# Eight conditioning units loaded and multiplied between the units of the first projection, and the last two behind the odd mixer's output product

## The chip, the cores and the metric

The kernel runs on one core of a Trainium2 chip. A core has a matrix engine (TensorE, PE in the rows; its weight loads are PEld), a vector engine (DVE), a scalar engine (ACT), GpSimd (POOL) and a queue engine (SyncE, SP) which here only issues transfers. Each engine works through its own instructions in order and waits for the others by semaphores. The metric is device microseconds (us) from start to end of the program.

## What is computed

Two layers of a streaming encoder, on 256 tokens of width 1024. Of each layer's conditioning, six rows of 1024 values come from one vector times a weight matrix of 1024 x 6144:

```python
c_act = jax.nn.silu(c)
mod = c_act @ cond_w[layer] + cond_b[layer]
sh_m, sc_m, g_m, sh_f, sc_f, g_f = jnp.split(mod, 6, axis=-1)
h = x * (1.0 + sc_m) + sh_m
y = even_mixer(h, ...) if layer % 2 == 0 else retention_mixer(h, ...)
x = layer_norm(ALPHA * x + g_m * y, ...)
h = x * (1.0 + sc_f) + sh_f
y = swiglu(h, ...) if layer % 2 == 0 else moe_swiglu(h, ...)
x = layer_norm(ALPHA * x + g_f * y, ...)
```

The even mixer begins with a projection `h @ w_in`; its first 1536 columns go through a causal convolution of width 4 and a SiLU and become q, k and v of a gated delta rule, of which q and k are divided by their length (`l2_normalize`); further columns are a gate z and q, k, v of a sliding-window attention. Then come the delta rule in chunks of 64 tokens, the attention and an output projection. The odd mixer is a retention over four heads with an output projection. The last part sends each token to two of eight experts.

## The kernel before

**Units and the ring.** All weights before the experts stream through a ring of three slots (`ring`) in units of 512 columns, 2 MB each (the unit `("ev_in", 5)` is 1 MB). The list of `stream_units()` is the order in which SP issues the loads, and unit n goes to slot n modulo 3. SP waits (`slot_read`) before it issues a load until the unit that had the slot before was read: for a conditioning unit that is when TensorE has multiplied it (`cond_used`), for the others when all four parts of it have been split. Before the change the list is: four conditioning units (two rows of 512 for each of shift and scale of the first step, `FIRST_COND`), the projection's units `ev_in` 0, 1, 2, 5, 4, 3, the other twenty conditioning units, `ev_out`, and so on to `od_out`; the experts' units follow it in a loop of their own.

**Splitting.** A product in float32 is made of three products in fp32r. Each unit is cut into four parts; ACT writes the high half of a part to `w_part` (line 1309), DVE the low half (line 1642), in three buffers, so that a part's high half can be written once TensorE has finished the part three before it (`part_read`). TensorE then does three products per pair of operands (lines 751 to 753). A unit of `ev_in` 0 to 2 (conv channels) is 96 products of 256 columns, a unit 4 or 3 is 48 of 512 columns, unit 5 is 48 of 256 columns.

**Conditioning.** `cond_rows()` (line 730) multiplies one conditioning unit, unsplit: 16 instructions in the trace, 512 columns wide, with `zc` as the small operand. The rows of a batch (`COND_BATCHES`) pile up in one PSUM bank, number 7; after the batch's last unit the bias is added (line 735) and ACT copies the bank to `acc` (`cond_kept`, line 1322). `cond(l, u)` (line 746) then spreads one row of it over the partitions and ACT copies it to `mod`. The calls of `cond_rows` stand by hand between the steps of TensorE's program: one unit behind `ev_in` 4, two behind `ev_in` 3, seventeen spread through the mixer up to its last product.

**The stretch in question.** TensorE projects units 0, 1, 2, 5, 4, 3; ACT copies the first three's results to `conv_x` (line 1291); DVE runs the convolution of each unit of channels in one block of 16 instructions (lines 1781 and 1783), between splits. Behind the projection follow: SiLU and squares on ACT (1363, 1366), their sums on TensorE (`l2`, 847), the square root on ACT (1370), the diagonal of it on DVE (1814), its spreading on TensorE (`l2_row`, 862), the decay rows (`g_row`, 854; `b_row`, 866; `g_after`, 870), and on DVE the scaling by `l2_row` (1819), the rotary step (1831), the decay matrices (1839 to 1853), the products with tokens (1859 to 1870) and the start `Y` of the inverse (1873), which TensorE turns (`xt`, 895). Six levels of an inverse follow (918), with the attention in between, then the chunk steps (998, 1004), the mixer's output (1019, 1021) and its turn (763). ACT's and DVE's orders are written by hand too. `psum_plan(pe_order())` gives each product its bank.

**The end of the odd mixer.** TensorE ends `od_out`, spreads the two rows `END_COND[2]` (line 746), turns the normalised tokens (763) and computes the router (`narrow`, 751 to 753). DVE and ACT do residual, moments and normalisation meanwhile (1673 to 1719, 1421, 1426).

## Time and profile before

| | us |
|---|---|
| median of 3 runs | 1715.4 (1714.05 to 1716.75) |
| the profiled execution | 1719.67 |
| its span, first to last instruction | 1717.8 |
| TensorE busy in it | 1614.4 (94%) |
| DVE busy | 1290.3 (75%) |
| ACT busy | 1008.5 (59%) |
| mean granted TensorE clock | 0.976 |

Busy time is a sum over the whole span, which has stages with different limits. The rows further down are from views of the same execution: a timeline (each row a run of equal instructions, with its start), windows (busy time of each engine in a stretch), waits, and the chain of work that ended last. Matmul ends are modelled, so that for TensorE the distance from one start to the next is the cost, not the duration printed.

### The profile page before, as it was taken

Reading aid. Unit: us, or ns where it says so; the run is one execution under the profiler, and the core shown is the slowest. Engines: PE = TensorE matmul, PEld = TensorE weight load, DVE = VectorE, ACT = ScalarE, POOL = GpSimd, SP = SyncE. Lnnn points to the kernel's source line nnn. Section 1 sums busy time; section 2 is a strip of 40 time slices with the busy share of each in tenths; the row PEclk is TensorE's granted clock in tenths of the full one; section 3 lists DMA queues with packets and bytes.
Section 4 is the critical chain, followed back from the end, with each engine's and each line's share of the span. In section 5 each row is a group of like instructions: output and inputs, shape, how many; then the busy total and the mean of one; then the engine's idle time right before and its main releaser. Section 6 shows DMA issues by size and latency. Waiting matters only on the chain.

```text
span 1717.8 us, 20079 instructions
## 1 busy us (share of the span) xinstructions
PE 1614.4 (94%) x7810; PEld 1291.7 (75%) x7810; DVE 1290.3 (75%) x1176; ACT 1008.5 (59%) x867; POOL 103.6 (6%) x78
## 2 busy tenths in 40 slices
PE   4887999999989999789999999999999999999996
PEld 1772776788868777568888888888888888888875
DVE  1573737665467665778888899899898888898987
ACT  0432225444444444357777777777777777777775
POOL 0000402020001000220000000000000000000004
PEclk8999999999999999889999999999999999999998
DMA  9349686875445444469999999999999999999994
GB/s 328 137 153 384 247 305 210 280 234 195 155 153 193 154 147 171 147 239 388 388 385 388 370 387 384 373 388 381 366 390 378 386 389 369 388 380 365 389 376 159
DMA packets 234370, 515.33 MB, mean 300 GB/s; under 512 B 8936, under 2 KB 40960, under 8 KB 234176
## 3 DMA queue, kind: packets, MB, share of 16 engines
q1 hardware_dynamic: 228272, 491.99, 78.6%
q10 hardware_dynamic: 2992, 11.79, 1.9%
q0 software_dynamic: 3008, 10.20, 1.9%
q8 instruction: 65, 1.06, 0.3%
q14 instruction: 33, 0.27, 0.0%
HBM read 507.15 MB, written 13.11 MB: 303 GB/s over the span
## 4 chain that ended last, share of the span: by engine, by line
PE 86%; DVE 7%; DMA 3%; issue 2%; ACT 2%; POOL 0%; POOLq 0%; DVEq 0%; SPq 0%
PE bank L751 25%; PE bank L753 25%; PE bank L752 25%; DMA ring<-in_cond_w 3%; PE bank L730 2%; PE bank L918 2%; PE bank L1182 1%; PE bank L746 1%; DVE arena L1783 1%; DVE w_part L1642 1%; ACT w_part L1309 1%; PE bank L1164 0%; DVE w_lo L1653 0%; PE bank L1173 0%; PE bank L763 0%
## 5 line engine op out<-in xcount | busy, mean ns | idle before, releaser
L1653 DVE TENSOR_TENSOR w_lo<-ring,w_hi 128x2048 fp32r<-128x2048 f32 x336 | 764.6, 2289 | 104.4 <-ACT w_hi L1538 102.6
L1538 ACT ACTIVATE w_hi<-ring 128x2048 fp32r<-128x2048 f32 x334 | 640.5, 1918 | 195.2 <-PE bank L753 190.4
L751 PE MATMUL bank<-w_lo,heT_hi 128*128 128x512 f32 x896 | 353.7, 395 | 3.8 <-DVE w_lo L1653 2.3
L753 PE MATMUL bank<-w_hi,heT_hi 128*128 128x512 f32 x896 | 349.7, 390 | 0.0
L752 PE MATMUL bank<-w_hi,heT_lo 128*128 128x512 f32 x896 | 349.0, 389 | 0.0
L1642 DVE TENSOR_TENSOR w_part<-ring,w_part 128x1024 fp32r<-128x1024 f32 (+1 forms) x162 | 200.6, 1249 | 179.4 <-ACT w_part L1309 175.3
L1309 ACT ACTIVATE w_part<-ring 128x1024 fp32r<-128x1024 f32 (+1 forms) x162 | 168.9, 1049 | 234.3 <-PE bank L753 228.8
L751 PEld LDWEIGHTS bank<-w_lo,heT_hi 128*128 128x128 f32 x896 | 168.3, 188 | 39.0 <-issue 5.9
L753 PEld LDWEIGHTS bank<-w_hi,heT_hi 128*128 128x128 f32 x896 | 168.2, 188 | 35.8
L751 PE MATMUL bank<-w_part,hT_hi 128*128 128x512 f32 (+1 forms) x448 | 178.9, 399 | 16.6 <-DVE w_part L1642 11.6
L752 PEld LDWEIGHTS bank<-w_hi,heT_lo 128*128 128x128 f32 x896 | 168.4, 188 | 33.7
L751 PE MATMUL bank<-w_lo,eT_hi 128*128 128x512 f32 x448 | 175.8, 393 | 0.0
L753 PE MATMUL bank<-w_part,hT_hi 128*128 128x512 f32 (+1 forms) x448 | 174.9, 390 | 0.0
L752 PE MATMUL bank<-w_part,hT_lo 128*128 128x512 f32 (+1 forms) x448 | 174.8, 390 | 0.0
L753 PE MATMUL bank<-w_hi,eT_hi 128*128 128x512 f32 x448 | 174.6, 390 | 0.0
L752 PE MATMUL bank<-w_hi,eT_lo 128*128 128x512 f32 x448 | 174.4, 389 | 0.0
L751 PEld LDWEIGHTS bank<-w_part,hT_hi 128*128 128x128 f32 x448 | 85.8, 191 | 39.2 <-DVE w_part L1642 14.4
L753 PEld LDWEIGHTS bank<-w_part,hT_hi 128*128 128x128 f32 x448 | 85.6, 191 | 17.6
L752 PEld LDWEIGHTS bank<-w_part,hT_lo 128*128 128x128 f32 x448 | 85.7, 191 | 16.9 <-issue 0.7
L753 PEld LDWEIGHTS bank<-w_hi,eT_hi 128*128 128x128 f32 x448 | 84.1, 188 | 17.7
L752 PEld LDWEIGHTS bank<-w_hi,eT_lo 128*128 128x128 f32 x448 | 84.2, 188 | 17.2
L751 PEld LDWEIGHTS bank<-w_lo,eT_hi 128*128 128x128 f32 x448 | 84.1, 188 | 16.9
(341 smaller groups left out, 1541.4 us busy)
## 6 DMA issues: line engine op xcount, KB each, us to landing
ring<-in_moe_w_up SPq DMA_DIRECT2D x224, 1024.0 KB, 8.6
ring<-in_moe_w_down SPq DMA_DIRECT2D x112, 1024.0 KB, 7.6
ring<-in_cond_w SPq DMA_DIRECT2D x24, 2048.0 KB, 10.9
ring<-in_ffn_w_up SPq DMA_DIRECT2D x22, 1024.0 KB, 9.0
ring<-in_od_w_in SPq DMA_DIRECT2D x8, 2048.0 KB, 7.8
ring<-in_ev_w_in SPq DMA_DIRECT2D x5, 2048.0 KB, 12.4
ring<-in_ffn_w_down SPq DMA_DIRECT2D x5, 2048.0 KB, 7.6
ring<-in_od_w_in SPq DMA_DIRECT2D x8, 1024.0 KB, 7.7
```

Source lines behind the costliest of these rows:

```text
L730: last = mm(bank[32 * j:32 * j + 32, :], zc[:, k, 31 - col:63 - col], w[:, k], start=(l, u) == COND_BATCHES[b][0] and k < 4, stop=False)
L746: mm(bank[:], cond_row[:, col:col + 1].broadcast_to([P, P]), acc[:, b % 2], start=True, stop=True) \
L751: mm(bank, lhs[0], rhs[1], start=start, stop=False)
L752: mm(bank, lhs[1], rhs[0], start=False, stop=False)
L753: return mm(bank, lhs[0], rhs[0], start=False, stop=stop)
L918: last = mm(bank[:, h * P:(h + 1) * P], lhs[:, n], rhs[:, n], start=True, stop=True)
L1182: last = nc.tensor.transpose(bank[:, j * P:(j + 1) * P], e_a[:, j * P:(j + 1) * P], ident)
L1309: f(part_buffer(key, 0), slot_part(act, key), ACT.Copy).then_inc(S["w_hi"], 1)
L1538: f(w_hi[:, n % 3], half_landed(act, it, u, half), ACT.Copy) \
L1642: tt(part_buffer(key, 1), slot_part(dve, key), part_buffer(key, 0).bitcast(F32), ALU.subtract).then_inc(S["w_lo"], 1)
L1653: tt(w_lo[:, buf], at, w_hi[:, buf].bitcast(F32), ALU.subtract).then_inc(S["w_lo"], 1)
L1783: last = stt(conv_y[:, ch], conv_x[:, ch, j:j + SEQ], w, conv_y[:, ch], ALU.mult, ALU.add)
```

## The change

**The stream.** Conditioning units (0,4) to (0,11) are put between the units of `ev_in`; ten follow the projection; the last two, (1,10) and (1,11), come behind `od_out`. `COND_BATCHES` is cut anew, with a fourth batch of two units, which has no bank of its own.

**TensorE.** One `cond_rows` stands behind each of `ev_in` 0, 1, 2 and 5, two behind 4, two behind 3: eight where three were. The sums of squares (`norms`) go in the middle of `ev_in` 4, the spreading of the norms (`norm_rows`) in the middle of `ev_in` 3. One call at the inverse's level 5 goes, and the last two units before the mixer's turn go; two are multiplied behind `od_out`.

**ACT and DVE.** The convolution's four taps are put one by one between splits; the gates and their logarithm go to the front, before the convolution; SiLU and squares of q and k go between the splits of `ev_in` 5 and 4. The normalisation's diagonal goes between the splits of `ev_in` 3. ACT spreads the last two rows after the turn.

**Buffers.** `norm` and `zc` get memory of their own (they shared it with the low halves of the turned tokens and with `mod`), and the scratch for software DMA is set to 4096 bytes.

```diff
-COND_BATCHES = (tuple((0, u) for u in FIRST_COND), tuple((0, u) for u in range(4, N_COND)) + tuple((1, u) for u in range(3)),
-                tuple((1, u) for u in range(3, N_COND)))
+COND_BATCHES = (tuple((0, u) for u in FIRST_COND), tuple((0, u) for u in range(4, N_COND)) + tuple((1, u) for u in range(5)),
+                tuple((1, u) for u in range(5, 10)), ((1, 10), (1, 11)))
+ROWS_BATCHES = 3
...
-    order = c(0, *FIRST_COND) + e(0, 1, 2, 5, 4, 3) + c(0, *range(4, N_COND)) + c(1, *range(N_COND))
+    order = c(0, *FIRST_COND) + e(0) + c(0, 4) + e(1) + c(0, 5) + e(2) + c(0, 6) + e(5) + c(0, 7)
+    order += e(4) + c(0, 8, 9) + e(3) + c(0, 10, 11) + c(1, *range(10))
...
-    order += [("od_out", i) for i in range(4)]
+    order += [("od_out", i) for i in range(4)] + c(1, 10, 11)
...
-        norm = arena[:, LO_AT:LO_AT + 2048]
+        norm = sb("norm", [P, 2048])[:]
...
-        zc = mod[:, 11 * 512:11 * 512 + KC * 63].rearrange("p (k m) -> p k m", k=KC)
+        zc = sb("zc", [P, KC * 63])[:].rearrange("p (k m) -> p k m", k=KC)
...
                     if j < 3:
                         last.then_inc(S["piece_used"], 1)
+                cond_rows()
...
             project(("ev_in", 5), 0, 256)
-            project(("ev_in", 4), 0)
             cond_rows()
-            project(("ev_in", 3), 0)
+            project(("ev_in", 4), 0, second=norms, second_at=(2, 0))
             cond_rows(2)
-
-            pe.wait_ge(S["squared"], 1)
-            bank, full = to_fill(pe, "l2")
...
-            cond_rows()
+            project(("ev_in", 3), 0, second=norm_rows, second_at=(2, 0))
+            cond_rows(2)
 
             pe.wait_ge(S["g_rhs"], 1)
...
-            cond_rows()
-
-            for i in range(4):
-                if i == 2:
-                    cond_rows(2)
-                pe.wait_ge(S["l2_diag"], i // 2 + 1)
...
-                if l % 2:
+                if l in (1, 3):
                     cond_rows()
...
-            cond_rows(len(cond_order) - rows_next[0])
+            cond_rows(len(cond_order) - 2 - rows_next[0])
...
             down("od_out", (yT_hi, yT_lo), 4, RH * RV // P, od_between)
+            cond_rows(2)
             for key in END_COND[2]:
                 cond(*key)
...
+            split_to(part_no["ev_in", 5, 0] + 1)
+            gate_rows(0, "q_act")
+            split_to(part_no["ev_in", 5, 1] + 1)
+            square_rows(0, "q_act")
+            split_to(part_no["ev_in", 5, 2] + 1)
+            rows(2)
+            split_to(part_no["ev_in", 4, 0] + 1)
+            gate_rows(1, "k_act")
...
+                    if stage == 2 and t == 0:
+                        cond_kept(3)
...
+            for i, parts in enumerate((((1, 3), (2, 0), (2, 1), (2, 2)), ((2, 3), (5, 0), (5, 1), (5, 2)),
+                                       ((5, 3), (4, 0), (4, 1), (4, 2)))):
+                for j, (u, n) in enumerate(parts):
+                    split_part(u, n)
+                    conv(i, j)
+            split_part(4, 3)
+            split_part(3, 0)
...
-    nc = bacc.Bacc("TRN2", target_bir_lowering=False, num_devices=1)
+    nc = bacc.Bacc("TRN2", target_bir_lowering=False, num_devices=1, dynamic_dma_scratch_size=4096)
```

SP's order of loads from the first `ev_in` unit on, with what each waits for, before (`cond_used`: a conditioning unit multiplied; `w_lo`: a projection unit split):

```order
7 L642 DMA ring<-in_ev_w_in 128x8x512 [waits cond_used] x3
8 L642 DMA ring<-in_ev_w_in 128x8x256 [waits w_lo]
9 L642 DMA ring<-in_ev_w_in 128x8x512 [waits w_lo] x2
10 L642 DMA ring<-in_cond_w 128x8x512 [waits w_lo] x3
11 L642 DMA ring<-in_cond_w 128x8x512 [waits cond_used] x17
```

and after:

```order
7 L644 DMA ring<-in_ev_w_in 128x8x512 [waits cond_used]
8 L644 DMA ring<-in_cond_w 128x8x512 [waits cond_used]
9 L644 DMA ring<-in_ev_w_in 128x8x512 [waits cond_used]
10 L644 DMA ring<-in_cond_w 128x8x512 [waits w_lo]
11 L644 DMA ring<-in_ev_w_in 128x8x512 [waits cond_used]
12 L644 DMA ring<-in_cond_w 128x8x512 [waits w_lo]
13 L644 DMA ring<-in_ev_w_in 128x8x256 [waits cond_used]
14 L644 DMA ring<-in_cond_w 128x8x512 [waits w_lo]
15 L644 DMA ring<-in_ev_w_in 128x8x512 [waits cond_used]
16 L644 DMA ring<-in_cond_w 128x8x512 [waits w_lo]
```

The loads of `ev_in` 2, 5 and 4 now each wait until TensorE has multiplied a conditioning unit that stands between the projection's units.

TensorE behind the projection's last unit, before (L730 conditioning products, L847 `l2`, L854 `g_row`, L862 `l2_row`, L866 `b_row`):

```order
471 L730 MATMUL bank7<-ring,mod 32x512 x16
472 L847 MATMUL bank2<-cst,arena 128x1 x16
473 L730 MATMUL bank7<-ring,mod 32x512 x8
474 L854 MATMUL bank3<-arena,cst 128x512
475 L854 MATMUL bank4<-arena,cst 128x512
476 L730 MATMUL bank7<-ring,mod 32x512 x8
477 L862 MATMUL bank5<-arena,cst 128x512
478 L862 MATMUL bank6<-arena,cst 128x512
479 L730 MATMUL bank7<-ring,mod 32x512 x16
```

and after, at the same place:

```order
480 L732 MATMUL bank7<-ring,zc 32x512 x16
481 L867 MATMUL bank0<-arena,cst 128x512
482 L867 MATMUL bank1<-arena,cst 128x512
483 L871 MATMUL bank2<-arena,cst 128x512
484 L871 MATMUL bank3<-arena,cst 128x512
485 L732 MATMUL bank7<-ring,zc 32x512 x8
486 L875 MATMUL bank4<-small,cst 128x8
```

The sums and the spreading of the norms have gone up into the projection, and `g_row` (now L867) follows two conditioning units directly.

DVE around the second block of the convolution, before (L1642 low halves, L1781 and L1783 the taps):

```order
36 L1642 TENSOR_TENSOR w_part<-ring,w_part 128x2x256 x3
37 L1781 TENSOR_SCALAR arena<-arena,small 128x256 x4
38 L1783 SCALAR_TENSOR_TENSOR arena<-arena,small 128x256 x12
39 L1642 TENSOR_TENSOR w_part<-ring,w_part 128x2x256
```

and after:

```order
59 L1837 TENSOR_SCALAR arena<-arena,small 128x256 x4
60 L1670 TENSOR_TENSOR w_part<-ring,w_part 128x2x256
61 L1839 SCALAR_TENSOR_TENSOR arena<-arena,small 128x256 x4
62 L1670 TENSOR_TENSOR w_part<-ring,w_part 128x2x256
63 L1839 SCALAR_TENSOR_TENSOR arena<-arena,small 128x256 x4
64 L1670 TENSOR_TENSOR w_part<-ring,w_part 128x2x256
65 L1839 SCALAR_TENSOR_TENSOR arena<-arena,small 128x256 x4
```

No split stands behind more than one tap of the convolution.

## Rows read from the trace of the kernel before

**Rows 1.** The page, busy tenths in 40 slices of 43 us.
```profile
DMA  9349686875445444469999999999999999999994
```

**Rows 2.** TensorE's waits, 58 to 300 us: line, releaser, us in total, times, longest.
```profile
PE bank L730 <- DMA ring<-in_cond_w: 8.2, 4, 3.5
PE bank L751 <- DVE w_part L1642: 5.4, 3, 3.9
```

**Rows 3.** Windows: length, busy us (instructions) of PE, PEld, DVE, ACT, POOL, PEclk, DMA, GB/s.
```profile
130.00:150.00 20.00, 16.86 (x114) 8.09 (x112) 5.27 (x6) 9.95 (x12) 0.00 (x0) 1.00 1.05 389
717.00:731.00 14.00, 8.74 (x40) 6.01 (x40) 11.47 (x17) 5.60 (x8) 0.41 (x1) 0.54 0.01 3
```

**Rows 4.** Timeline of TensorE, projection and conditioning: start, us, instruction, idle before it.
```profile
59.36 0.28 PE L753 MATMUL bank<-hT_hi,w_part 128*128 128x256 f32 x1
59.48 0.28 PE L751 MATMUL bank<-hT_lo,w_part 128*128 128x256 f32 x1
130.14 0.39 PE L752 MATMUL bank<-w_part,hT_lo 128*128 128x512 f32 x1
130.37 0.39 PE L753 MATMUL bank<-w_part,hT_hi 128*128 128x512 f32 x1
135.64 1.92 PE L730 MATMUL bank<-ring,mod 128*32 128x512 f32 x16 [1.67 <-DMA ring<-in_cond_w]
137.53 3.73 PE L847 MATMUL bank<-cst,arena 128*128 128x1 f32 x32
143.04 1.98 PE L854 MATMUL bank<-arena,cst 128*128 128x512 f32 x4
157.34 3.64 PE L730 MATMUL bank<-ring,mod 128*32 128x512 f32 x16 [3.50 <-DMA ring<-in_cond_w]
```

**Rows 5.** Transfers issued in 60 to 80 us: KB, us from issue to landing.
```profile
ring<-in_ev_w_in SPq DMA_DIRECT2D x1, 2048.0 KB, 7.6
ring<-in_ev_w_in SPq DMA_DIRECT2D x1, 1024.0 KB, 5.1
```

**Rows 6.** The chain that ended last: start, us, what.
```profile
126.39 9.21 DMA ring<-in_cond_w
```

**Rows 7.** The page, costliest groups: count, busy us, mean ns, idle before.
```profile
L1642 DVE TENSOR_TENSOR w_part<-ring,w_part 128x1024 fp32r<-128x1024 f32 (+1 forms) x162 | 200.6, 1249 | 179.4 <-ACT w_part L1309 175.3
L1309 ACT ACTIVATE w_part<-ring 128x1024 fp32r<-128x1024 f32 (+1 forms) x162 | 168.9, 1049 | 234.3 <-PE bank L753 228.8
```

**Rows 8.** Timeline of DVE: the second convolution block, its splits, the first decay step, level 5.
```profile
97.66 5.09 DVE L1783 SCALAR_TENSOR_TENSOR arena<-arena,small 128x256 f32<-128x256 f32 x12
166.59 0.68 DVE L1839 TENSOR_TENSOR arena<-bank,cst 128x512 f32<-128x512 f32 x1
174.91 0.69 DVE L1853 TENSOR_TENSOR arena<-arena,cst 128x512 f32<-128x512 f32 x1 [2.09 <-ACT arena L1377]
224.72 0.69 DVE L1915 TENSOR_TENSOR arena<-arena,bank 128x512 f32<-128x512 f32 x1 [0.21 <-PE bank L918]
```

**Rows 9.** Timeline of TensorE: the turn that starts the inverse, and level 5.
```profile
183.88 0.66 PE L895 MATMUL bank<-cst,arena 128*128 128x128 f32 x4 [0.46 <-DVE arena L1873]
224.62 1.92 PE L730 MATMUL bank<-ring,mod 128*32 128x512 f32 x16
```

**Rows 10.** Timeline of TensorE: the mixer's last turn.
```profile
266.36 0.66 PE L763 MATMUL bank<-cst,hs 128*128 128x128 f32 x4 [0.32 <-DVE hs L1965]
```

**Rows 11.** Timeline at the end of the odd mixer, TensorE and ACT.
```profile
710.21 1.88 PE L746 MATMUL bank<-acc,small 128*128 128x512 f32 x4
717.85 1.97 PE L763 MATMUL bank<-cst,hs 128*128 128x128 f32 x8 [5.76 <-DVE hs L1719]
...
724.61 1.90 ACT L1505 ACTIVATE w_hi<-ring 128x2048 fp32r<-128x2048 f32 x1
```

**Rows 12.** Timeline of POOL and ACT at the end: the first gather and the weighing.
```profile
1681.12 2.70 POOL L2343 DMA_INDIRECT hs<-slots,slot_of  x1 [922.78 <-DVE w_lo L1653]
...
1694.06 1.13 ACT L1528 ACTIVATE hs<-hs,mod 128x1024 f32<-128x1024 f32 x1
```

More of the change, by code:

```diff
@@ new lines, in _ @@
+            act.wait_ge(S["pads_zero"], 1)
+            for u in range(2):
+                split_ahead("ev_in", u)
+                rows(u)
+            split_to(part_no["ev_in", 5, 0] + 1)
[6 more added lines that the diff above has]
+            gate_rows(1, "k_act")
+            split_to(part_no["ev_in", 4, 1] + 1)
@@ new lines, in _ @@
+            square_rows(1, "k_act").then_inc(S["squared"], 1)
+            split_to(part_no["ev_in", 4, 2] + 1)
+            for t in range(NT):
+                bank, free = filled(act, "ev_in", 5, t)
+                f(att_qk[:, t, SH:], bank[:, 0:P].rearrange("p (h d) -> p h d", h=SKV), ACT.Copy).then_inc(S["k_raw"], 1)
+                f(att_v[:, t], bank[:, P:2 * P], ACT.Copy).then_inc(free, 1)
+            split_to(part_no["ev_in", 3, 0] + 1)
+            bank, free = filled(act, "l2")
+            f(l2_col, bank[:, 0:2 * NTH], ACT.Sqrt, bias=eps_n).then_inc(free, 1)
```

128 lines of the change are left out of this document (66 added, 62 removed).

## The prediction

> **What bounds the kernel now.** I read the page's slices first: the transfers are over 90% busy in the first slice, in the fourth (129 to 172 us) and from the nineteenth on, but only three and four tenths in the second and third, 43 to 129 us [rows 1]. That unevenness is what the change works on. Then TensorE's waits up to 300 us: 8.2 us for conditioning weights and 5.4 us for low halves of weights lead the list [rows 2]. The windows say where: from 130 to 150 us TensorE is busy 16.9 of 20 us while the transfers run without a gap (share 1.05) at 389 GB/s [rows 3], 5.4 us for 2 MB. So the ring idles while the projection runs, since its three slots hold projection units that are freed slowly, and behind the projection TensorE, and the mixer's chain with it, stand behind loads. The experts run with TensorE full and the same loads as before; nothing in the change touches them but where they start. I take the whole effect as a shift of their start.
>
> **The change part by part.** I rebuild TensorE's line from its first projection product, at 59.0 us in either kernel (three products ahead of the row at 59.36 [rows 4]), since nothing ahead of it changes.
>
> *Projection.* A 256-column product costs 0.12 us from start to start (59.36 to 59.48), a 512-column one 0.23 us (130.14 to 130.37) [rows 4]. Units 0 to 2 are 288 of the first kind, 34.6 us; unit 5 is 48, 5.8 us; units 4 and 3 are 96 of the second, 21.8 us. Eight conditioning units at 1.9 us (135.64) [rows 4] are 15.2 us, the sums of squares 3.7 us (137.53), the spreading 2.0 us (four products 512 columns wide, as at 143.04). The sum is 83.1 us, to 142.1 us without a wait. Before, the projection ended near 132 us (the product at 130.37 is one of its last) without the norms and with three conditioning units; the mixer's chain hangs on `g_row` and the norms, not on conditioning.
>
> *Convolution.* A tap is 1.7 us (a third of the 5.09 us of 12 instructions) [rows 8] and stands before one split of 1.2 us [rows 7]. Both are 2.9 us, as long as TensorE takes for a part of units 0 to 2 (24 times 0.12) and a little over the 2.7 us of units 4 and 3. Three buffers cover that, so the 5.4 us of waits for low halves [rows 2] go to nothing, or to some tenths in unit 4.
>
> *The ring.* This is where a new wait comes in. The load of `ev_in` 4 now has to wait for the slot of a conditioning unit, (0,6), which TensorE multiplies behind unit 2: at 59.0 + 34.6 + 3 x 1.9 = 99.3 us. A 2 MB load alone landed after 7.6 us [rows 5], one with another behind it after 9.2 us [rows 6]. It lands at 106.9 to 108.5 us, its first part is split 1.05 + 1.25 us later [rows 7], at 109.2 to 110.8. TensorE has by then done unit 5 and one conditioning unit and is ready at 107.0 us. It waits 2.2 to 3.8 us; I take 2.6, near the single load, since the next load is issued 3 us later. The loads of unit 5 (released at about 85.8, 5.1 us [rows 5], needed at 99.3) and of unit 3 (released when unit 4 is split, some 9 us before need) come in time. The projection then ends, with the last two conditioning units, at 144.7 us.
>
> *The chain behind it.* `g_row` is the next product. Before, it stood at 143.0 us [rows 4], but DVE began on it only at 166.6 us [rows 8], behind the scaling by the norms, which waited for conditioning loads. Now DVE has scaled by about 138 us. It needs the product of the first tile (0.5 us) and ACT's exponential with its signals (some 1.2 us, an estimate from the 1.05 us of an ACT instruction twice as wide [rows 7]) and begins at 146.4: 20.2 us sooner. The wait of 2.1 us at 174.9 [rows 8], for an exponential that stood behind `g_after` and so behind conditioning products, goes too, as `g_after` comes 4 us behind `g_row`. The turn that starts the inverse moves from 183.9 us [rows 9] to 161.6: minus 22.3 us. I count the two apart.
>
> *Level 5.* Its conditioning product, 1.9 us at 224.6 [rows 9], goes. The next products need DVE's last subtraction of that level, the first tile's before 224.7, the second's at 225.4 [rows 8]. I take 1.5 us, between 1.1 and 1.9.
>
> *The mixer's last two units*, 3.7 us ahead of the turn: nothing. The turn behind them waited for DVE all the same (0.32 us, at 266.4) [rows 10]. What goes is only what TensorE did in a wait. The price is that TensorE then stands idle for about 3.5 us. After an idle stretch of that length the same 16 conditioning instructions took 3.64 us instead of 1.92 (157.34) [rows 4]: half the granted clock. The four spread rows and the first products of the output projection would be slower by up to 3.6 us; I take 1.5, as part of it hides behind the split that they wait for.
>
> *Clock elsewhere.* The same can happen behind the new wait for unit 4 and in the gap of about 2.5 us before 161.6. The row at 157.34 puts one such event at 1.7 us for the conditioning product, and with what follows it at some 2.4. I take one event of 2.4, with nothing and two as ends.
>
> *The end of the odd mixer.* 32 conditioning products (3.7 us), 0.4 us of bias and a copy stand behind the last product, on TensorE, from about 710.2 us on, where it was idle for 5.8 us [rows 11]. It is ready again at about 717, before 717.9. Cost nothing; without that cover 1 to 4 us. The experts' first loads begin after these products, near 712, and need 16 us for three units, to 728; the first split of one is at 724.6 [rows 11], needs only the first megabyte, and the transfers were idle from 717 to 731 in any case (0.01) [rows 3]. TensorE ran that stretch at a mean clock of 0.54 [rows 3] behind its idle time; with the products in the gap some of it may run at the full one. Of 8.7 busy us I take 1 off, between 0 and 2.6.
>
> *Sum:* -20.2 - 2.1 - 1.5 + 1.5 + 2.4 - 1.0 = -20.9 us. It is made against an execution of 1719.7 us whose span is 1717.8; the median of the runs is 1715.4, 4.3 us lower, of which I know no part to lie in these stretches. So 1715.4 - 20.9 = **1694.5 us**. The bounds of the terms: -20.2 can be -19.0 with the later landing, the wait for the exponential 2.1 stays, level 5 1.1 to 1.9, the two clock terms 0 to 3.6 and 0 to 4.8, the end 0 to -2.6. The gains at their greatest are 22.3 + 1.9 + 2.6 = 26.8 us, at their least 19.0 + 2.1 + 1.1 - 3.6 - 4.8 = 13.8: 1688.6 to 1701.6.
>
> The Trainium skill, TensorE: Matmul & The Clock Gate, Part 1 and its case of thin-M matmuls, says that the throttled clock is the default, that activity releases it, and that a loop with an exposed transfer wait pays the release anew at each pass. The trace agrees at 157.34, after 3.5 us of waiting, and not at 135.64, where 1.7 us of waiting left the full 1.92 us [rows 4]. [...]
>
> **The rivals.** *Loads late at several places.* Loads and products are now coupled: a slot is free only when TensorE has passed the conditioning unit in it, and a load cannot be sped up. Against it: the transfers have 30 units for 200 us, and I find one place with a deficit. For it: the loads for the conditioning units behind the projection start only at 138 us, and three products, at 1.9 us each with 2 to 4 us of other work between them, meet loads 5.4 us apart. If `ev_in` 3 or two of these are waited for as well, each 2 to 3 us and one more clock event of 2.4, it is 8 to 9 us: 1703.
>
> *More than forecast.* The clock stays up in all gaps and at the router, the shift is the whole 22.3 plus 1.9 plus 2.6: 1688.5.
>
> *The descriptors' room.* The last four gathers start at 1681.1 us, 2.7 us each, and ACT takes up the first at 1694.1 [rows 12]. If the smaller scratch for software DMA holds only one of them at a time, each waits for the one before, with 7.6 us as for a load that stands alone [rows 5] instead of 2.7: (7.6 - 2.7) x 3 = 15 us later, of which some 3 are cover, since ACT comes to the first only at 1694.1 and to the last some 3 us behind it. That gives 1706.5. For it speaks only that the number is set low; each gather is a small transfer of 128 rows. The Trainium skill, SBUF — State Buffer, size table, calls 16 KiB of a partition the carveout of the ring for software descriptors; a quarter of it is left here. No run so far shows a ring filling up.
>
> *Slower: the products were cover.* Seventeen conditioning products in the mixer became ten because they stood in waits; if DVE's and ACT's chain from `g_row` to the inverse has its old length counted from the end of the projection, removal brings nothing. The projection ends 12.6 us later (144.7 against 132.1), and what moved with it saves only its own 5.7 us: plus 6.9, 1722.3. It decides at `g_row`: this holds if DVE's first decay step comes 23.5 us behind it as before (166.6 against 143.0), that is at 168. Against it: those 23.5 us hold most of the 8.2 us of waits for loads and the norms' steps, which are done earlier now.
>
> **How the numbers follow.** Forecast, within 1688.6 to 1701.6: 0.66. Late loads (1703, 1701 to 1707): 0.15. More than forecast (1685 to 1688.6): 0.10. Descriptors: 0.04. Slower: 0.05. The range 1686 to 1704 leaves out the slower case, most of the descriptors', a third of the late loads and a little of the best. A change of 0.2% (3.4 us) is about what a measurement of this kernel can tell from none. Faster by more: 0.94; within: 0.02; slower: 0.04.
>
> **What would show it.** Right: no wait of TensorE for `in_cond_w` up to the inverse, or tenths; one wait for the first part of `ev_in` 4, 2 to 4 us near 107; `g_row` near 145; DVE's first decay step within 2 us of it; the inverse's first turn near 161.6; the mixer's last turn near 243 with TensorE idle before it; the odd mixer's turn near 697 instead of 717.9; and from there the same distance to the end, less 1 us. Wrong: a first decay step long behind `g_row` (the slower case); several waits for `ring` between 100 and 160 (late loads); gathers 7 us apart at the end (descriptors); a chain through the router longer than before, because ACT's copy of the fourth batch holds up the second tile.

## The result and the profile after

| | before | after |
|---|---|---|
| median, runs side by side | 1714.72 us (1713.8 to 1716.75) | 1704.09 us (1703.38 to 1706.78) |
| the profiled execution, its span | 1719.67, 1717.8 us | 1703.49, 1701.7 us |
| mean granted TensorE clock | 0.976 | 0.980 |

The ratio is 0.9939 (95%: 0.9922 to 0.9956). The change makes the kernel 0.6% faster, some 10.6 us, where 20.9 were forecast: half of it. The time lies 2.5 us above the range of the sum (1688.6 to 1701.6) and at the very edge of the wider one (1686 to 1704). A second set of runs (below) gave 1703.53 us and 0.9928 (0.9913 to 0.9943), so on which side of 1704 it falls is chance; that the gain is far below the forecast is not.

The page of after has the transfers where they were to be: slices two and three, at three and four tenths before [rows 1], are at six and seven.

```profile
DMA  9679565955445445589999999999999999999994
```

TensorE's waits from 50 to 300 us (line, releaser; us in total, times, longest) have no `in_cond_w` any more, where it led with 8.2 us [rows 2]. At the head is now a wait for the low half of a part, `w_part`, of up to 4.2 us. Before had one of nearly that size for `w_part` too [rows 2], with half clock behind it, but inside `ev_in` 5 and behind the second block of the convolution [rows 8] (row below); the new one stands ahead of `ev_in` 4 and behind a load. New is also one for DVE's `hs` ahead of the mixer's turn, 3.0 us. Both had been named ahead.

```profile
PE bank L753 <- DVE w_part L1670: 5.2, 2, 4.2
...
PE bank L765 <- DVE hs L2009: 3.4, 2, 3.0
```

Before, timeline of TensorE at the second part of `ev_in` 5:

```profile
103.41 0.58 PE L751 MATMUL bank<-w_part,hT_hi 128*128 128x256 f32 x1 [3.92 <-DVE w_part L1642]
```

The timeline of TensorE from the projection's start to the inverse's first turn (start, us, instruction, idle before it in brackets) answers to [rows 4, 9]:

```profile
56.15 0.29 PE L812 MATMUL bank<-cst,arena 8*128 8x8 f32 x2 [0.46 <-ACT arena L1297]
...
109.10 0.52 PE L753 MATMUL bank<-w_part,hT_hi 128*128 128x512 f32 x1 [4.19 <-DVE w_part L1670]
...
116.23 3.73 PE L847 MATMUL bank<-cst,norm 128*128 128x1 f32 x32
119.82 0.78 PE L753 MATMUL bank<-w_part,hT_hi 128*128 128x512 f32 x1
120.40 0.63 PE L754 MATMUL bank<-w_part,hT_lo 128*128 128x512 f32 x1
120.82 0.63 PE L755 MATMUL bank<-w_part,hT_hi 128*128 128x512 f32 x1
...
126.94 3.64 PE L732 MATMUL bank<-ring,zc 128*32 128x512 f32 x32
136.09 3.60 PE L855 MATMUL bank<-norm,cst 128*128 128x512 f32 x8
148.65 1.98 PE L867 MATMUL bank<-arena,cst 128*128 128x512 f32 x4
...
165.63 0.66 PE L900 MATMUL bank<-cst,norm 128*128 128x128 f32 x4 [1.83 <-DVE norm L1917]
167.31 1.07 PE L900 MATMUL bank<-cst,norm 128*128 128x128 f32 x4 [1.01 <-DVE norm L1917]
```

Read it by distances. The 24 products from 109.10 to 116.23 take 7.13 us and the 24 from 119.82 to 126.94 take 7.12, where 0.23 us a product makes 5.5. From 120.40 to 120.82 it is 0.42 us from start to start: half the full clock. The second of these stretches has no idle time ahead of it, only the sums of squares at 116.23. The window from 110 to 150 us says the same in one row (length, busy us of PE, PEld, DVE, ACT, POOL, granted clock, DMA share, GB/s): TensorE is busy without a gap, at a clock of 0.92.

```profile
110.00:150.00 40.00, 40.00 (x202) 27.08 (x201) 18.68 (x30) 14.64 (x21) 0.00 (x0) 0.92 0.77 270
```

How late the load is, the chain of waits shows (start, us, what): issued at 97.17, it lands 9.27 us later, and ACT and DVE make the first part of it.

```profile
97.17 9.27 DMA ring<-in_ev_w_in
106.53 1.06 ACT w_part L1315
107.61 1.24 DVE w_part L1670
```

DVE's first decay step follows `g_row` within 1.9 us, where it followed after 23.5 [rows 4, 8]. DVE had nothing to do for 8.19 us before it:

```profile
150.51 0.69 DVE L1883 TENSOR_TENSOR arena<-bank,cst 128x512 f32<-128x512 f32 x1 [8.19 <-ACT arena L1397]
```

At the mixer's turn ([rows 10] before) TensorE waits 3.01 us behind the first half of it (16 products in all: 8, 4 and 4 in the rows), then runs the second half and the spreading rows slowly; at the end of the odd mixer ([rows 11] before) it waits 0.93 us ahead of the turn, where it waited 5.76, and 3.01 us inside it, where it waited 2.29; the four last gathers stand 2.7 us apart as in [rows 12].

```profile
242.19 1.09 PE L765 MATMUL bank<-cst,hs 128*128 128x128 f32 x8
246.29 1.12 PE L765 MATMUL bank<-cst,hs 128*128 128x128 f32 x4 [3.01 <-DVE hs L2009]
247.83 1.12 PE L765 MATMUL bank<-cst,hs 128*128 128x128 f32 x4 [0.42 <-DVE hs L2009]
248.74 5.59 PE L748 MATMUL bank<-acc,small 128*128 128x512 f32 x8
253.76 0.80 PE L753 MATMUL bank<-w_part,hT_hi 128*128 128x512 f32 x1
...
701.34 1.26 PE L765 MATMUL bank<-cst,hs 128*128 128x128 f32 x8 [0.93 <-DVE hs L1747]
705.61 1.97 PE L765 MATMUL bank<-cst,hs 128*128 128x128 f32 x8 [3.01 <-DVE hs L1747]
...
729.49 0.47 PE L753 MATMUL bank<-w_lo,heT_hi 128*128 128x512 f32 x1 [1.69 <-DVE heT_lo L2139]
...
1667.94 2.39 POOL L2387 DMA_INDIRECT mod<-slots,slot_of  x1 [0.30 <-issue]
1670.63 2.40 POOL L2387 DMA_INDIRECT hs<-slots,slot_of  x1 [0.30 <-issue]
```

### The profile page after: what moved, and what is told of

Same layout as the page of the kernel before. It is cut to its first block, busy times and chain, and to the rows that moved or that the text cites. A ratio compares the mean times of both kernels' runs of the same rounds, so it can differ in the third digit from the quotient of the medians.

```text
span 1701.7 us, 20099 instructions
## 1 busy us (share of the span) xinstructions
PE 1610.3 (95%) x7818; PEld 1292.7 (76%) x7818; DVE 1290.8 (76%) x1176; ACT 1010.6 (59%) x869; POOL 103.7 (6%) x78
## 4 chain that ended last, share of the span: by engine, by line
PE 88%; DVE 6%; DMA 2%; issue 2%; ACT 1%; POOL 0%; POOLq 0%; SPq 0%; DVEq 0%; ACTq 0%
PE bank L753 26%; PE bank L755 26%; PE bank L754 26%; PE bank L732 2%; PE bank L923 2%; DMA ring<-in_cond_w 2%; PE bank L1188 1%; PE bank L748 1%; DMA ring<-in_ev_w_in 1%; DVE w_part L1670 0%; ACT w_part L1315 0%; PE bank L1170 0%; PE bank L765 0%; DVE w_lo L1681 0%; PE bank L1179 0%
## 5 line engine op out<-in xcount | busy, mean ns | idle before, releaser
L753 PEld LDWEIGHTS bank<-w_part,hT_hi 128*128 128x128 f32 x448 | 85.7, 191 | 39.6 <-issue 13.8
L754 PEld LDWEIGHTS bank<-w_hi,eT_lo 128*128 128x128 f32 x448 | 84.2, 188 | 17.0
L753 PEld LDWEIGHTS bank<-w_lo,eT_hi 128*128 128x128 f32 x448 | 84.1, 188 | 16.9
```

Of the source, the lines that this page charges most:

```text
L753: mm(bank, lhs[0], rhs[1], start=start, stop=False)
L754: mm(bank, lhs[1], rhs[0], start=False, stop=False)
```

## The experiments

The theory, A: the shift forecast is there, but each place where TensorE now stands idle costs its wait and half clock behind it, and some of these places were priced too low or left out. The rivals: the units among the projection bring nothing and the gain is from norms and convolution alone; what is repaired at one place is only waited for at the next; the last two units cost wherever they stand; and the reference execution was itself an odd one. All times are medians of several runs beside runs of the kernel before.

| run | us | ratio to before (95%) |
|---|---|---|
| before again | 1715.02 | 1.0001 (0.9991 to 1.0010) |
| after again | 1703.53 | 0.9928 (0.9913 to 0.9943) |
| (0,6) earlier | 1699.84 | 0.9914 (0.9900 to 0.9929) |
| last two units back | 1703.14 | 0.9930 (0.9917 to 0.9942) |
| before, last two units moved | 1718.46 | 1.0024 (1.0015 to 1.0033) |
| both edits | 1694.49 | 0.9884 (0.9869 to 0.9898) |
| both, `g_row` a unit sooner | 1692.43 | 0.9862 (0.9847 to 0.9877) |
| not spread | 1710.75 | 0.9970 (0.9956 to 0.9983) |
| norms late | 1703.63 | 0.9929 (0.9911 to 0.9947) |
| norms 32 wide | 1703.28 | 0.9933 (0.9915 to 0.9951) |
| `g_row` sooner, norms 32 wide | 1695.92 | 0.9871 (0.9850 to 0.9892) |

### The two kernels once more

No edit.

> The kernel before once more, for a second profiled execution of it. Theory A (the profiled execution that the prediction was read from carried extra clock losses in the stretches that the change removes; its span was about 4 us above what the median stands for): this one's span is 1713 to 1715 us, and the turn that starts the inverse stands at 179 to 182 us instead of 183.9. Theory B (the stretches are the same in every execution and the 4 us lie elsewhere, among the experts): the turn stands within 0.5 us of 183.9, and the span differs by what happens behind 745 us.

> The changed kernel once more, for a second profiled execution and more times. Theory A (its losses belong to the program): the wait for the first part of ev_in 4 is 3.5 to 4.3 us again, with half clock behind it and behind the sums of squares, 3.0 us of wait ahead of the mixer's turn and 7.3 to 8 us from there to the first product of the output projection; ratio 0.993 to 0.995. Rival B (the first execution was an unlucky one): one or more of these absent, time 1697 to 1700.

The second execution of before has a span of 1712.6 us, 5.2 below the first. Aligned row by row, 2.2 us of that come ahead of the projection (its start is at 56.56 instead of 58.80), where the spreading rows stand, and 1.6 in the mixer's output, behind an idle stretch of 1.26 us; both are half clock in the one and full clock in the other. The rest is in smaller pieces.

```profile
39.38 3.70 PE L746 MATMUL bank<-acc,small 128*128 128x512 f32 x8 [0.73 <-ACT acc L1322]
...
56.56 0.29 PE L810 MATMUL bank<-cst,arena 8*128 8x8 f32 x2 [0.46 <-ACT arena L1291]
...
251.72 1.13 PE L998 MATMUL bank<-arena 128*128 128x128 f32 x8 [1.26 <-issue]
...
262.07 0.66 PE L763 MATMUL bank<-cst,hs 128*128 128x128 f32 x4 [0.32 <-DVE hs L1965]
...
266.30 0.47 PE L751 MATMUL bank<-w_part,hT_hi 128*128 128x512 f32 x1
```

The first execution of before took 5.75 us for the row at 39. So theory A of this run is about right on the span but wrong on the place: the turn of the inverse comes at 181.22 instead of 183.88, yet its distance from the projection's start is the same (124.7 and 125.1). The forecast's first two distances were not distorted by this.

The stretch at 251.72 is one that the forecast left out. Short idle stretches stand close together there in every trace, the last two of 0.77 and 1.26 us. In eleven of the thirteen traces the mixer's output runs at half clock behind them, 1.4 to 3.0 us longer than here; only this execution and the one of before with the last two units moved ran it at the full clock. After pays it twice out of twice.

```profile
236.09 2.05 PE L1003 MATMUL bank<-arena 128*128 128x128 f32 x8 [1.26 <-issue]
```

After repeated gave most of its losses again: the wait is 4.33 us, half clock stands behind it and, for 3.2 us, behind the sums of squares, and 3.01 us of wait stand ahead of the turn's second half. From there to the first product of `ev_out` it is 6.6 us, less than the 7.3 to 8 that theory A expected, since the half clock began one quarter of the turn later. Rival B, an unlucky first execution with 1697 to 1700 us now, is out, though the half clock behind the inverse's turn is absent this time. From here on positions are counted from the projection's start (the row of line 810 or 812), which differs by up to 3.9 us between executions for reasons ahead of all that changed.

### The wait for `ev_in` 4: conditioning unit (0,6) earlier

```diff
                     if j < 3:
                         last.then_inc(S["piece_used"], 1)
-                cond_rows()
+                    if (u, j) == (2, 1):
+                        cond_rows()
+                if u < 2:
+                    cond_rows()
```

> The kernel after, with the conditioning unit (0,6) multiplied behind the second of the four parts of ev_in 2 instead of behind the fourth, so that its slot is free some 5.8 us sooner and ev_in 4 is loaded that much sooner. Theory A (the wait for the first part of ev_in 4, 4.2 us, and the half clock behind it cost the missing time): the wait goes, the products behind it run at the full clock at once, g_row stands at 142.5 to 143.5 instead of 148.65 and the time is 4 to 6 us below the changed kernel's, ratio to before about 0.990 to 0.991. If the half clock behind the norms (119.8 us) comes from the wait ahead, it goes too (the lower end); if from the norms' products themselves it stays (the upper end). Rival B (what comes earlier here only waits at the next place: loads behind ev_in 4 come at the ring's own pace): g_row 147 to 148.7, the time within 1 us of the changed kernel's, ratio 0.993 to 0.994.

```profile
56.70 0.29 PE L812 MATMUL bank<-cst,arena 8*128 8x8 f32 x2 [0.46 <-ACT arena L1300]
...
105.67 0.47 PE L753 MATMUL bank<-w_part,hT_hi 128*128 128x512 f32 x1 [0.22 <-DVE w_part L1673]
111.23 3.63 PE L850 MATMUL bank<-cst,norm 128*128 128x1 f32 x32
120.39 3.64 PE L732 MATMUL bank<-ring,zc 128*32 128x512 f32 x32
125.04 0.47 PE L753 MATMUL bank<-w_part,hT_hi 128*128 128x512 f32 x1 [1.01 <-DVE w_part L1673]
143.27 1.98 PE L870 MATMUL bank<-arena,cst 128*128 128x512 f32 x4
```

The wait is 0.22 us, both halves of unit 4 take 5.5 us (105.67 to 111.23 and from 114.8 to 120.39), `g_row` comes 86.6 us behind the start instead of 92.5: 5.9 us sooner in the rows, 4.2 in the medians. Theory A holds, at its lower end. Rival B is right in a small part: 1.01 us is waited for again, ahead of `ev_in` 3, whose load is issued when unit 4 has been split. In the runs with both edits this wait is 1.78 us (first) and 1.09 us (third).

### The half clock behind the sums of squares

Norms late:

```diff
-            project(("ev_in", 4), 0, second=norms, second_at=(2, 0))
+            project(("ev_in", 4), 0)
+            norms()
```

> The changed kernel with the sums of squares (32 products with one column out) behind the last part of ev_in 4 instead of in its middle; the wait of 4.2 us for its first part stays. It asks where the second stretch of half clock comes from (119.8 us, behind the sums of squares, 1.2 to 1.6 us). Theory A (the wait alone brings it, some 10 us later): it stays near 119.8, now in the middle of the projection's products, and the time is within 0.5 us of the changed kernel's. Rival B (it takes the one-column products some microseconds behind a wait): the third and fourth parts of ev_in 4 run at the full clock, and the conditioning products behind the norms or the first of ev_in 3 are slow instead, or none: 0 to 1.6 us faster.

Norms 32 wide:

```diff
-    mm(bank[:, b:b + 1], norm[:, b * P:(b + 1) * P], ones[:, 0:1], ...)
+    mm(bank[:, 32 * b:32 * b + 32], norm[:, b * P:(b + 1) * P], ones[:, 0:32], ...)
...
-    f(l2_col, bank[:, 0:2 * NTH], ACT.Sqrt, ...)
+    f(l2_col, bank[:, 0:512:32], ACT.Sqrt, ...)
```

> The changed kernel with the 32 products of the sums of squares 32 columns wide instead of one (the same sum in each column). It asks whether their single column is what brings the half clock behind them, as it moved with them when they stood later. Theory A (products of one column leave TensorE almost idle, and the clock falls behind them): the third part of ev_in 4 runs at 0.23 us a product at once, norms still 3.6 to 3.9 us since each loads 128 columns of weights anyway, g_row 1.2 to 1.6 us sooner, time 0.5 to 1.6 us below the changed kernel's. Rival B (the fall comes from the wait some 10 us before, or by chance): half clock at 119 to 123 us stays, time the same.

With the norms late, the slow stretch moves with them (first row below, then the conditioning products at 5.34 us instead of 3.64). Rival B of that run is right: it is not the echo of the wait. But 32 columns instead of one did not take it away: the products behind the norms still go at 0.43 us each. From the norms' start to the conditioning products it is 10.7 us, as in after, where 9.15 to 9.17 are the full clock (three traces). The loss is the same 1.6 us, and the time is the same. So the place of the stretch is known and its cause stays open. Of the traces that have the norms in the projection, the stretch is there in after twice, with the last two units back, not spread, norms late, norms wide and `g_row` sooner; it is absent in those of (0,6) earlier, of both edits, and of the last run below. The wait ahead was 0 to 1.0 us in these three, but 0.3 and 1.1 in two of the others. With the sums in their old place, behind the projection, both traces of before show none of it, and the one of before with the last two units moved has it in the sums themselves (5.37 us instead of 3.73) and behind them. So neither the single column nor the place in the projection is the cause, and a wait of 3 us or more ahead is not needed; no run shows what decides.

```profile
122.79 3.63 PE L847 MATMUL bank<-cst,norm 128*128 128x1 f32 x32
126.35 5.34 PE L732 MATMUL bank<-ring,zc 128*32 128x512 f32 x32
```
```profile
114.48 4.01 PE L847 MATMUL bank<-cst,norm 128*128 128x32 f32 x32
...
118.88 0.63 PE L754 MATMUL bank<-w_part,hT_lo 128*128 128x512 f32 x1
119.31 0.63 PE L755 MATMUL bank<-w_part,hT_hi 128*128 128x512 f32 x1
```

### The last two units

Put back into after (the main lines; `COND_BATCHES` and ACT's copy of the fourth batch go back with them):

```diff
-    order += [("od_out", i) for i in range(4)] + c(1, 10, 11)
+    order += [("od_out", i) for i in range(4)]
...
-            cond_rows(len(cond_order) - 2 - rows_next[0])
+            cond_rows(len(cond_order) - rows_next[0])
...
             down("od_out", (yT_hi, yT_lo), 4, RH * RV // P, od_between)
-            cond_rows(2)
```

> The kernel after, with the last two conditioning units back ahead of the mixer's last turn (the second half of the change undone). Theory A (TensorE's idle time before that turn costs half clock behind it, 1.4 to 1.7 us, and nothing is gained at the odd mixer's end): 1 to 2 us faster than the changed kernel, ratio to before 0.992 to 0.993; the spreading rows behind the turn take 3.6 us instead of 5.6. Rival B (the forecast's own end term: moving them brings 1 us at the router): 0.5 us faster to 0.5 us slower than the changed kernel. Rival C (the two units cost TensorE their 3.7 us wherever they stand): 2 us or more slower, ratio 0.995.

Moved in before, alone, with the same lines and the smaller scratch (`dynamic_dma_scratch_size=4096`):

> The kernel before, with only the last two conditioning units moved behind the odd mixer's last product, and the smaller room for descriptors. Theory A: 1 to 2 us slower than before (half clock behind the mixer's last turn, no gain at the end), ratio 1.0006 to 1.0012, and the last gathers at the distances that they have before. Rival B (forecast: +1.5 and -1.0): 0 to 0.5 us slower. Rival C (the units did nothing but fill a wait): within 0.3 us of before. Rival D (the room for descriptors holds the gathers up): 5 to 15 us slower, with gathers 7 us apart.

Compare the same products. The turn's last four start at 247.74 in after with the units back (rows below) and at 247.83 in after; the row at 246.29 in after is the four ahead of them, which here are part of the twelve at 245.90. From the end of the mixer's output, where the two units or the turn's first half follow, to the last four it is 5.63 to 5.65 us in all thirteen traces, with the units there (242.11 to 247.74) or with 3.01 us of idle time (242.19 to 247.83). So the turn is DVE's, and the units ahead of it cost nothing. What differs is the stretch from the last four to the first product of `ev_out`: 4.24 us with the units back, 5.93 in after. The turn's last four and the spreading rows take 2.4 us more at half clock, and 0.7 of it hides. So the rows show 1.7 us lost, as theory A said, with the spreading rows at 3.60 instead of 5.59. The medians show 1.0, or 0.4 against after's second set, within their intervals; the times alone do not tell theory A from rival B. Rival C is out.

```profile
242.11 3.64 PE L732 MATMUL bank<-ring,zc 128*32 128x512 f32 x32
...
245.90 1.53 PE L765 MATMUL bank<-cst,hs 128*128 128x128 f32 x12
247.74 0.66 PE L765 MATMUL bank<-cst,hs 128*128 128x128 f32 x4 [0.31 <-DVE hs L2006]
248.24 3.60 PE L748 MATMUL bank<-acc,small 128*128 128x512 f32 x8
251.98 0.47 PE L753 MATMUL bank<-w_part,hT_hi 128*128 128x512 f32 x1
```

Before, with them moved, shows the same: the turn's last four at 261.99 instead of 262.07, the stretch behind them 5.82 us instead of 4.24, the first product of `ev_out` at 267.82 instead of 266.30. The last four gathers keep their 2.7 us, so rival D is out and the descriptors' room costs nothing here. The median is 3.9 us above before's (2.6 to 5.7 by the interval), more than the 1.5 us of these rows and more than theories A to C said. The two traces differ by 3.1 us, of which 1.6 is half clock at 1667 us, behind an idle time of 2.32 us that every kernel here has and that cost half clock in two traces of thirteen:

```profile
1665.35 1.19 PE L1166 MATMUL bank<-cst,arena 128*128 128x128 f32 x8 [2.32 <-issue]
1666.19 0.77 PE L752 MATMUL bank<-w_lo,eT_hi 128*128 128x512 f32 x1
```

Why the median lies 2.4 us above the 1.5 of the rows stays open.

### Both edits, and one step further

```diff
             project(("ev_in", 3), 0, second=norm_rows, second_at=(2, 0))
-            cond_rows(2)
+            cond_rows()
...
                 mm(bank[:], ones, b_rhs[:, GH * t:GH * t + GH], ...)
-            cond_rows()
+            cond_rows(2)
```

The first run is (0,6) earlier and the last two units back; the second adds the lines above; the third adds the norms 32 wide to the second.

> The changed kernel with the two edits of the earlier runs together: conditioning unit (0,6) behind the second part of ev_in 2, and the last two conditioning units back ahead of the mixer's turn. Theory A (two separate costs, each from a wait of TensorE and the half clock behind it): the gains add, 4.2 and 1.0 us, to 5 to 6 us below the changed kernel, ratio to before 0.989 to 0.991, first product of the output projection near 247. Rival B (the earlier projection only makes the later wait for DVE longer, they overlap): no better than the early unit alone, ratio 0.991 to 0.992.

> As the run with both edits, and of the two conditioning units between the projection and g_row one stands behind b_row (TensorE then multiplies two there). TensorE waited 1.8 us for DVE ahead of the inverse's first turn, and ran some products behind it at half clock. Theory A (that wait is DVE's chain from g_row, so g_row 1.9 us sooner fills it): g_row 1.9 us sooner, the wait for norm ahead of xt 0 to 0.3 us, the turn 1.8 us sooner and up to 1.4 us of clock besides; 1.5 to 3 us below the run with both. Rival B (TensorE's own work between g_row and the turn is the chain, it grows by the unit): the turn at most 0.3 us sooner, the time within 0.7 us of the run with both.

> The run with both edits and g_row one unit sooner, and the sums of squares 32 columns wide. Theory A: no half clock in the projection, g_row 86.1 us behind the projection's start less the 1.5 us of half clock seen there, that is 84.6; ratio to before 0.985 to 0.987. Rival B (as above): g_row 86 us behind the start, ratio 0.986 to 0.988.

The two edits add up, and to more than they gave alone (4.2 and 1.0): 9.6 us below after, at 1694.5 us. In the rows, from the projection's start to the first product of `ev_out`, they give 3.9, 2.2 and together 8.8; the difference is mostly half clock behind the inverse's turn, which each of the two alone still had and this one has not. After's second execution has not got it either, so this part of the gain may be chance. The window that stood at 0.92 in after is at the full clock:

```profile
110.00:150.00 40.00, 38.22 (x216) 23.33 (x219) 19.11 (x34) 13.99 (x19) 2.50 (x2) 1.00 0.87 315
...
159.03 0.66 PE L903 MATMUL bank<-cst,norm 128*128 128x128 f32 x4 [1.83 <-DVE norm L1917]
```

With `g_row` a unit sooner the wait ahead of the inverse's turn falls from 1.83 to 0.47 us, though not to nothing, and the turn comes 103.5 us behind the start instead of 104.2, this execution having 1.6 us of half clock in the projection that the other had not. Theory A is right in the main: DVE's chain was the later one, and a later one by 0.47 us it still is. By the medians it is worth 2.1 us, with intervals that overlap; in the rows the first product of `ev_out` comes 0.5 us sooner, or some 2 without that half clock. The wide norms on top change nothing that the times can tell (1695.92, 0.9871). That trace has no half clock in the projection, but two waits there of 0.99 and 1.09 us, and `g_row` comes 85.7 us behind the start: not the 84.6 of theory A, nearly the 86 of rival B. The lowest time of the study is the second's, 0.9862; the third is not distinguishable from it.

### The spreading undone

```diff
-    order = c(0, *FIRST_COND) + e(0) + c(0, 4) + e(1) + ... + c(1, *range(10))
+    order = c(0, *FIRST_COND) + e(0, 1, 2, 5, 4, 3) + c(0, *range(4, N_COND)) + c(1, *range(10))
```

In TensorE's program the calls behind `ev_in` 0, 1, 2 and 5 go, one stands behind `ev_in` 4, and the five calls up to level 1 take two units each.

> The changed kernel with its new places for the norms, the convolution and the last two units, but with the conditioning units loaded and multiplied behind the projection as before (one behind ev_in 4, two behind ev_in 3, then two at each of five places up to level 1): the spreading alone undone. Theory A (the spreading brings the loads forward; without it TensorE waits for in_cond_w again, 8 to 14 us in all up to level 1, against the 4.2 us of wait and 3.2 us of half clock at ev_in 4 that go): g_row near 132, waits for ring<-in_cond_w back, first turn of the inverse 163 to 170, the time 1 to 6 us above the changed kernel, ratio 0.994 to 0.998. Rival B (the gain of the change is all from norms and convolution done earlier; the spread of loads is neutral or a cost): the time 0 to 4 us below the changed kernel, ratio 0.991 to 0.994. Rival C (the products were cover: no gain is left): ratio 1.000.

```profile
PE bank L731 <- DMA ring<-in_cond_w: 12.0, 6, 3.5
...
132.35 1.98 PE L864 MATMUL bank<-arena,cst 128*128 128x512 f32 x4
...
163.14 1.09 PE L897 MATMUL bank<-cst,norm 128*128 128x128 f32 x8
...
172.10 2.62 PE L731 MATMUL bank<-ring,zc 128*32 128x512 f32 x16 [3.46 <-DMA ring<-in_cond_w]
```

Theory A holds: `g_row` near 132, 12.0 us of waits for `in_cond_w` back, the turn at 163.1, and a time 6.7 us above after (5.3 by the ratios), at or just above its 1 to 6 us. The turn is no later than in after; the time is lost behind it, where four units are still to be loaded and multiplied up to level 1, in after two. So of the change's 10.6 us the spreading brings some 5 to 7. The rest comes from the other parts together (norms, convolution, gates, level 5), less what the last two units cost; no run takes these apart. That the products had been cover (rival C) is out.

## Why the prediction was wrong in size and right in kind

The four distances, in us, with the forecast's from its own sum:

| | before, 1st and 2nd | forecast | after, 1st and 2nd |
|---|---|---|---|
| projection's start to `g_row` | 84.2, 84.2 | 85.9 | 92.5, 94.3 |
| `g_row` to the inverse's turn | 40.8, 40.4 | 16.9 | 17.0, 17.0 |
| turn to first product of `ev_out` | 86.7, 85.1 | 86.7 | 88.1, 87.2 |
| that product to the end of the span | 1447.2, 1446.3 | 1446.2 | 1447.9, 1447.6 |

**The step that failed** is the length of the projection up to `g_row`: 85.9 us in the sum, 92.5 and 94.3 measured. Its wait for `ev_in` 4 was taken at 2.6 us and is 4.2, the spreading of the norms at 2.0 and is 3.6, and half clock inside it, 3.2 to 4.8 us, stood in the sum only as part of 2.4 us for the clock as a whole. The mechanism is otherwise as forecast.

**Right.** The second line, the core of the forecast (-20.2 and -2.1): DVE and ACT do everything behind `g_row` at once, to 0.1 us. No wait for `in_cond_w`; one for `ev_in` 4; TensorE idle 3 us ahead of the mixer's turn, and the two units there pure cover; the convolution beside the splits without a wait. Level 5 gave 1.9 us where no half clock ate it (68.6 to 68.9 us from the inverse's turn to the mixer's output, instead of 70.5). The rivals are out: no second late load, gathers unchanged, no cover.

**The projection's length**, in after's first execution, was 6.6 us too short in the sum, 4.2 after the 2.4 allowed for the clock elsewhere. Four pieces make it. The wait is 4.19 us instead of 2.6: I took the load at nearly the 7.6 us of one that stands alone, since the next is issued 3 us later, and it took 9.27, the other end. That reason was a weak one: a load with the next one 1.7 us behind it landed after 7.84 us (after's trace, issued at 128.93), and the load of `ev_in` 3, issued at 117.02 with the next one 12 us behind, after 9.06. Half clock behind the wait, 1.6. Half clock behind the sums of squares, 1.6 (3.2 in the second execution), which no row of before could show, since there the conditioning products and `g_row` behind them ran full [rows 4]. And the spreading of the norms, 3.6 instead of 2.0: I took the duration of `g_row`'s row, x4, for four products, but that row is two products of two instructions; `norm_rows` is eight. The first and second go when the load is 5.8 us sooner, as the run with (0,6) earlier showed; the third went with them there, but stood again in one of the four traces with the load sooner (`g_row` sooner), so it is not the wait's alone.

**Ahead of the mixer's turn** the forecast was right in kind and in size. The two units were cover, and the half clock behind the idle time was priced at 1.5 us, part of it hidden; in after it is 1.7 net, with 0.7 hidden (0.8 to 2.2 net in the seven traces with the units moved, over 4.24 without). What the sum had wrong is that an end term of 1.0 would make most of it good.

**The end of the odd mixer** was to give 1.0. From the turn's first row to the first expert product it is 27.3 to 27.9 us in six traces without the units there and 26.2 to 28.2 in seven with them: 0.4 on the mean, and in after's first execution a loss of 0.8 against before's second. That the units themselves cost nothing there was right: the turn's first row stands 7.87 us behind the last product of `od_out` in all thirteen. The idle time of 5.76 us ahead of the turn becomes 0.93, the 2.29 us inside the turn becomes 3.01, and the half clock behind them stays.

**Between**, half clock behind the inverse's turn (167.31: 1.07 instead of 0.66) cost 1.8 us and ate what level 5 gave, in the first execution of after and not in the second. Half clock in the mixer's output cost 1.4 us in the first and 3.0 in the second, against before's second execution, which ran full there; before's first paid 1.6 itself. And 0.9 us went in the first product of `ev_out` and in products from 483 to 488 us, behind a wait that both kernels have. These were covered only by the 2.4 us allowed for the clock as a whole. With 4.2, 3.1, 2.6 us on the first, third and fourth lines against before's second trace, the missing 10 us are all placed. With (0,6) earlier and the last two units back the kernel stands at 1694.5 us. That this is the forecast's number is chance: it is another kernel, and part of the way to it is half clock that stayed away.

The 4.3 us between the reference execution and the median, of which I knew no place, fit what separates the two executions of before: the clock ahead of the projection (2.2) and in the mixer's output (1.6).

The traces of this case put half clock behind every idle stretch of TensorE of 3 us and above (109.10, 246.29). Below that it is now so, now so: behind 1.83 us ahead of the inverse's turn and 1.01 in it, five traces run at half clock (after's first among them) and two at the full one (after's second, both edits); behind 2.68 us, in the run with wide norms, the first half of unit 4 ran at the full clock. The Trainium skill, TensorE: Matmul & The Clock Gate, Part 1, has the throttle's case of a loop that waits for a transfer, some 3 to 5 us each time, and pays anew at each pass; the traces agree at waits of that length. The same part says that the slow stretch at a kernel's first products varies from run to run. The traces show the like somewhat later, behind the first loads: the spreading row ahead of the projection took 5.75 us in one execution of before and 3.70 in the other, and the projection starts between 54.86 and 58.80 us.

## What to carry to other kernels

When a slot is released by work that you have just moved, take its load at the slower of the durations seen, and release the slot earlier than the last possible place: here one conditioning unit moved by 5.8 us gave back 4.2 us. Price an idle stretch of TensorE of 3 us or more at another 0.8 to 2.6 us behind it, also where its own length costs nothing because TensorE waits there in any case, and don't take filling work out of one. Compare the same instruction in two traces: a row merges equal instructions, and an idle time cuts it, so that the row with the idle time need not be the one that it stands against. Count instructions by the code, not by the width of a row: two rows of one line can hold different numbers of products.

## What the runs showed of the hardware

- Half clock can stand behind products that left no gap. Behind the 32 sums of squares (one column out each, 3.6 us), the granted clock fell in seven traces of ten, for 1.6 to 1.7 us of loss in six and 3.2 in one, also when they were moved, and also when they were 32 columns wide.
- An idle time of 2.1 to 2.3 us costs half clock in some executions and none in others: 2.32 us near the end in two traces of thirteen (1.3 to 1.6 us lost at 1653 and 1667), 2.1 us in the odd mixer in two (1.3 us at 626 and 635). Where 2.3 and 0.8 to 1.4 us of idle time stand close together, ahead of the retention (470 to 500 us), all thirteen pay. Where 0.8 and 1.3 us do, ahead of the mixer's output, eleven of thirteen pay, 1.4 to 3.0 us. The two profiled executions of before differ by 5.2 us, of which 3.8 are two such stretches.
- A 2 MB load that was issued while no other ran landed after 7.6 us in one case (before, `ev_in`) and 9.27 in another (after, `ev_in` 4); when the next one is issued does not explain it (see above).
- A room of 4096 bytes for software descriptors changed nothing for four gathers in a row: 2.7 us apart with it and without.
